# Output gate as sigmoid and product, norms within the next quarter, three pairs of banks, centre tap on ScalarE

**Profiler page.** One profiled execution on the slowest core, in us unless ns is written; L12 is line 12 of the kernel. 1 busy time (PEld: TensorE's weight loads), 2 busy tenths in 40 slices (PEclk: granted clock), 3 DMA queues, 4 the chain that ended last, 5 costly groups with the idle time before them and its releaser, 6 DMA issues.

```text
span 2356.7 us, 35915 instructions; the slowest of 8 cores (2344.4 to 2356.7 us)
## 1 busy us (share of the span) xinstructions
PE 2117.4 (90%) x12400; PEld 1005.1 (43%) x12400; DVE 1147.4 (49%) x1562; ACT 788.3 (33%) x1141; POOL 894.6 (38%) x929
## 2 busy tenths in 40 slices
PE   2587868999998999999988787799999999999997
PEld 1245433444443444444444453344444444444443
DVE  1668786793336212221366568678433721222226
ACT  2676735222224110011147683632222521001111
POOL 3558551794434230210146445259544400000011
PEclk8898989999999999999999898899999999999999
DMA  9364444224141453232263943612314022212213
GB/s 217 82 103 79 76 97 91 45 37 107 23 104 33 78 116 65 49 64 43 65 157 62 174 112 61 145 28 54 92 34 104 14 45 41 45 28 41 47 25 143
DMA packets 69664, 178.39 MB, mean 76 GB/s; under 512 B 31472, under 2 KB 44528, under 8 KB 60272
## 3 DMA queue, kind: packets, MB, share of 16 engines
q0 software_dynamic: 18544, 95.82, 24.4%
q1 hardware_dynamic: 50944, 80.28, 12.7%
HBM read 236.25 MB, written 35.65 MB: 115 GB/s over the span
## 4 chain that ended last, share of the span: by engine, by line
PE 75%; DVE 9%; issue 5%; ACT 5%; DMA 4%; SPq 1%; POOL 0%; DVEq 0%; ACTq 0%; POOLq 0%
PE ps L791 50%; PE ps L1187 13%; PE ps L1145 4%; PE ps L1127 3%; DMA wp<-wt 3%; DVE ntmp L770 1%; PE ps L688 1%; DVE sg_t L1717 1%; PE ps L883 1%; PE ps L1003 1%; DVE PT L1700 1%; SPq L2177 1%; DVE ring L1481 1%; ACT h L709 1%; PE ps L1118 1%
## 5 line engine op out<-in xcount | busy, mean ns | idle before, releaser
L791 PE MATMUL ps<-h,wp 128*128 128x512 bf16 x6272 | 1456.0, 387 | 93.2 <-POOL h L711 18.8
L791 PEld LDWEIGHTS ps<-h,wp 128*128 128x128 bf16 x6272 | 616.4, 99 | 858.1 <-issue 167.6
L1935 DVE TENSOR_TENSOR act<-ps,sil 128x512 bf16<-128x512 f32 x176 | 121.4, 691 | 483.6 <-PE ps L791 474.0
L607 POOL DMA_DIRECT2D wp<-wt x120 | 68.5, 571 | 688.8 <-PE ps L791 510.9
L1441 ACT ACTIVATE sil<-ps 128x512 f32<-128x512 f32 x176 | 104.6, 597 | 643.5 <-PE ps L791 643.4
L1187 PE MATMUL ps<-act,wp 128*128 128x512 bf16 x1408 | 305.5, 379 | 4.1 <-DVE act L1935 4.1
L1429 ACT ACTIVATE sg<-ps 128x512 f32<-128x512 f32 x256 | 152.9, 597 | 383.2 <-PE ps L791 365.1
L1875 DVE SCALAR_TENSOR_TENSOR x<-ps,mod,x 128x512 f32<-128x512 f32 x192 | 144.2, 751 | 241.5 <-PE ps L1187 194.1
L1187 PEld LDWEIGHTS ps<-act,wp 128*128 128x128 bf16 x1408 | 137.5, 98 | 171.1 <-issue 5.9
L1855 POOL TENSOR_TENSOR mt<-mt,pr 128x512 f32<-128x512 f32 x96 | 145.5, 1515 | 125.8 <-DVE pr L1830 124.0
L670 POOL TENSOR_TENSOR sq<-x 128x512 bf16<-128x512 f32 x80 | 92.8, 1177 | 158.7 <-DVE x L1875 90.7
(11 more groups left out here) (149 smaller groups left out, 2140.1 us busy)
## 6 DMA issues: line engine op xcount, KB each, us to landing
...
```

Of the source, the lines that this page charges most:

```text
L791: i = K.pe.e.matmul(K.ps[bank][:], lhsT=wt[:, off + kc * step:off + kc * step + 128], rhs=K.h[:, kc, GS[g]], start=(kc == 0), stop=(kc == ...
L1935: dve.e.tensor_tensor(out=K.ffa[:, jj, GS[g]], in0=K.ps[2 * (u % 2) + 1][:], in1=K.sil[u % 2][:], op=ALU.mult).then_inc(*S["fact"].up((l, ...
```

**Starting point.**

| what | us |
|---|---|
| runs shown | 2503.51, 2360.88, 2454.07 |
| their median | 2454.07 |
| profiled execution | 2357.88 |
| its span, slowest core (7) | 2356.7 |
| spans of the eight cores | 2344.4 to 2356.7 |
| granted clock of core 7, mean | 0.962 |

**Change tried.** It has five parts.

1. *Output gate.* The Silu of G at the end of step s becomes a Sigmoid in step s+1 (stage d), behind em, that signals gsig; VectorE multiplies it by G's bank behind the keys of stage a, and this product signals osilu.
2. *Norms within the next quarter.* Statistics stand behind the second unit; VectorE's normalisations of quarter g-1 between units 3 and 7 of quarter g; squares and affines are interleaved on ScalarE and GpSimd, and the two or three loads of weights that stood among the affines come behind squares and affines of the last quarter. The last quarter's norm is spread over the units 2 to 5 of up; in layer 1 it stands within step -2.
3. *Three pairs of banks.* Up turns through pairs of banks 0 to 5, down through four of them, the ones not held by the last units; waits name the single reader of a bank. Layer 1 starts with banks 0 and 1 marked as held by the last down units, and no other wait.
4. *Centre tap.* ScalarE writes the centre tap of C's filter.
5. *Load of wgb.* Group 2 of the bands is loaded ahead of the eight pu loads of channel 0. The signal "ones" becomes part of "zero".

The diff, cut to its core:

```diff
-WG_AT = {9: (2,), 11: (3,), 13: (4, 5), 15: (6, 7)}
+WG_AT = {11: (3,), 13: (4, 5), 15: (6, 7)}
...
+def norm_of(l, s):
+
+    if l == 0:
+        return s + 3 if s < 1 else None
+    return 3 if s == -2 else None
...
@@ pe_wo
-            if g and n == 3:
+            if g and n == 1:
                 pe_stat(K, (l, "f"), g - 1)
...
+def up_banks(hf, u):
+
+    return (((4, 5), (0, 1), (2, 3)), ((0, 1), (2, 3), (4, 5)))[hf][u % 3]
+
+
+def down_bank(hf, u):
+
+    return ((2, 3, 4, 5), (4, 5, 0, 1))[hf][u % 4]
...
@@ pe_ffn
-            b = 2 * (u % 2)
+            zg, zu = up_banks(hf, u)
             h_ready(K, pe, (l, "f"), g)
-            if u < 2:
+            if u >= 3:
+                pe.wait_ge(S["fact"], (l, hf) + F_ORDER[hf][u - 3])
+            elif u:
                 if hf:
-                    pe.wait_ge(S["x_ff"], (l, 0, KC - 1, 3))
+                    pe.wait_ge(S["x_ff"], (l, 0, KC - 1, 2 * u - 1))
                 else:
-                    pe.wait_ge(S["x_wo"], (l, KC - 1, 3))
-            else:
-                pe.wait_ge(S["fact"], (l, hf) + F_ORDER[hf][u - 2])
...
             else:
-                pe.wait_ge(S["fact"], (l, hf, 10, 3))
+                pe.wait_ge(S["fact"], (l, hf, 10, 1 + u // 2))
+            pe.wait_ge(S["fact"], (l, hf, 10, g))
...
@@ pe_program
-        if l:
-            pe.wait_ge(S["x_ff"], (l - 1, 1, KC - 1, 3))
-        K.last, K.used = ({}, []) if l else ({2: ("LN", (0, "m"), 3)}, [])
+        K.last, K.used = ({b: ("FF", l - 1) for b in (0, 1)}, [0, 1]) if l else ({2: ("LN", (0, "m"), 3)}, [])
...
+def act_centre(K, l, ch, g):
+    act, S = K.act, K.S
+    act.wait_ge(S["cu"], (l, ch, min(g + 1, 3)))
+    if ch * 4 + g >= 2:
+        act.wait_ge(S["uc"], (l,) + divmod(ch * 4 + g - 2, 4))
+    act.e.activation(out=K.accc[(ch * 4 + g) % 2][:], in_=K.ucp[:, 64 + g * GT:64 + (g + 1) * GT], func=AF.Copy, scale=cp(K, f"ccw{l}", ch * 3 + 1, 1)).then_inc(
+        *S["ccp"].up((l, ch, g, "centre")))
...
@@ act_step, behind em
+    if d is not None and second(d):
+        act.wait_ge(S["pg"], (l, d))
+        if d not in (4, 5):
+            act.wait_ge(S["ob"], (l, {12: 6, 13: 7}.get(d, d - 2)))
+        act.e.activation(out=K.sgl[d % 2][:], in_=K.ps[K.bank[("G", l, d)]][:], func=AF.Sigmoid).then_inc(*S["gsig"].up((l, d)))
...
@@ act_step, at its end
-    if c is not None and second(c):
-        act.wait_ge(S["pg"], (l, c))
-        if c not in (4, 5):
-            act.wait_ge(S["ob"], (l, {12: 6, 13: 7}.get(c, c - 2)))
-        act.e.activation(out=K.sgl[c % 2][:], in_=K.ps[K.bank[("G", l, c)]][:], func=AF.Silu).then_inc(*S["osilu"].up((l, c)))
...
@@ dve_fill_c
-        dve.e.tensor_scalar(out=acc[:], in0=u[:, 64:64 + GT], scalar1=cp(K, f"ccw{l}", ch * 3 + 1, 1), scalar2=0.0, op0=ALU.mult, op1=ALU.add).then_inc(*step())
-        before()
+        dve.wait_ge(S["ccp"], (l, ch, g, "centre"))
...
@@ dve_step, behind the keys
+    if d is not None and second(d):
+        dve.wait_ge(S["gsig"], (l, d))
+        dve.e.tensor_tensor(out=K.sgl[d % 2][:], in0=K.ps[K.bank[("G", l, d)]][:], in1=K.sgl[d % 2][:], op=ALU.mult).then_inc(*S["osilu"].up((l, d)))
...
@@ dve_quarters
-            if g and n >= 6:
-                dve_nt(K, tag, g - 1, [n - 6])
-            elif g >= 2:
-                dve_nt(K, tag, g - 2, [n + 2])
+            if g:
+                dve_nt(K, tag, g - 1, {3: (0,), 4: (1, 2), 5: (3,), 6: (4, 5), 7: (6, 7)}.get(n, ()))
...
-    dve_nt(K, tag, NG - 2, range(2, KC))
...
@@ dve_program
-                if hf == 0 and u == 2:
-                    dve_nt(K, (l, "f"), 3, range(KC))
+                if hf == 0 and 2 <= u < 6:
+                    dve_nt(K, (l, "f"), 3, (2 * u - 4, 2 * u - 3))
...
@@ sp_a_in
     if ch == 0:
         sp_wg_in(K, l, 1)
+        sp_wg_in(K, l, 2)
```

More of the change, by code:

```diff
@@ L755, in dve_nt @@
     norm_free(K, dve, tag)
-    dve.wait_ge(S["rstd"], (tag, g))
     for kc in kcs:
+        dve.wait_ge(S["rstd"], (tag, g))
         i = g * KC + kc
@@ L800, in bank_free @@
         return "au", rest
+    if what == "FF":
+        return "x_ff", (l, 1, KC - 1, 3)
     if what == "CX":
@@ L1059, in pe_step @@
         pe_F(K, l, f)
-    if l == 0 and s < 1:
-        pe_stat(K, (0, "m"), s + 3)
+    if norm_of(l, s) is not None:
+        pe_stat(K, (l, "m"), norm_of(l, s))
     if b is not None:
@@ L1183, in pe_ffn @@
             else:
-                pe.wait_ge(S["fact"], (l, hf, 10, 3))
+                pe.wait_ge(S["fact"], (l, hf, 10, 1 + u // 2))
+            pe.wait_ge(S["fact"], (l, hf, 10, g))
             for jj in range(11):
                 o = jj * 256 + (n % 2) * 128
-                i = pe.e.matmul(K.ps[u % 4][:], lhsT=wt[:, o:o + 128], rhs=K.ffa[:, jj, GS[g]], start=(jj == 0), stop=(jj == 10))
+                i = pe.e.matmul(K.ps[down_bank(hf, u)][:], lhsT=wt[:, o:o + 128], rhs=K.ffa[:, jj, GS[g]], start=(jj == 0), stop=(jj == 10))
             i.then_inc(*S["f2"].up((l, hf, n, g)))
             u += 1
-            if hf and g and n == 3:
+            if hf and g and n == 1:
                 pe_stat(K, after, g - 1)
@@ L1352, in act_step @@
                          bias=K.lbt[:, l, dr * 2 + p:dr * 2 + p + 1]).then_inc(*S["lnf"].up((l, f)))
-    if l == 0 and s < 1:
-        act_rstd(K, (0, "m"), s + 3)
+    if norm_of(l, s) is not None:
+        act_rstd(K, (l, "m"), norm_of(l, s))
     if d is not None and second(d):
@@ L1384, in act_step @@
                 *S["vtm"].up((l, i)))
-    if l == 0 and s < 1:
-        act_affines(K, (0, "m"), s + 3)
+    if norm_of(l, s) is not None:
+        act_affines(K, (l, "m"), norm_of(l, s))
     act_fill(K, l, s, 2)
@@ L1393, in act_quarters @@
     for g in range(1, NG):
+        square(K, K.act, "act", tag, g, 0)
         act_rstd(K, tag, g - 1)
-        act_squares(K, tag, g)
+        square(K, K.act, "act", tag, g, 3)
         if tag != ("o",):
-            act_affines(K, tag, g - 1)
+            for kc in (0, 1, 3):
+                affine(K, K.act, "act", tag, g - 1, kc)
+        square(K, K.act, "act", tag, g, 6)
+        if tag != ("o",):
+            for kc in (4, 6):
+                affine(K, K.act, "act", tag, g - 1, kc)
 def act_program(K):
@@ L1440, in act_program @@
                     act.wait_ge(S["fact"], (l, 0, 10, 3))
-                act.e.activation(out=K.sil[u % 2][:], in_=K.ps[2 * (u % 2)][:], func=AF.Silu).then_inc(*S["fsil"].up((l, hf, jj, g)))
+                act.e.activation(out=K.sil[u % 2][:], in_=K.ps[up_banks(hf, u)[0]][:], func=AF.Silu).then_inc(*S["fsil"].up((l, hf, jj, g)))
+                if hf == 0:
+                    for kc in {2: (0, 1), 3: (3,), 4: (4,), 5: (6,)}.get(u, ()):
+                        affine(K, act, "act", (l, "f"), 3, kc)
         act_quarters(K, (l + 1, "m") if l + 1 < L else ("o",))
@@ L1594, in dve_fill_c @@
         ch, g = C_OUT[n]
[L1595 removed]
+        dve.wait_ge(S["c1"], (l, ch, g, 4))
         dve.wait_ge(S["zcb"], (l, ch, g))
@@ L1728, in dve_step @@
             *S["ob"].up((l, d)))
-    if l == 0 and s < 1:
-        dve_nt(K, (0, "m"), s + 3, range(KC))
+    if norm_of(l, s) is not None:
+        dve_nt(K, (l, "m"), norm_of(l, s), range(KC))
     dve_fill(K, l, s, 1)
@@ L1864, in dve_quarter_x @@
         dve.wait_ge(S[f"xld{g}"], ("again", l))
-        c0, done, key = 16, "x_wo", (l, n, g)
+        c0, done, key, bank = 16, "x_wo", (l, n, g), u % 4
     else:
@@ L1873, in dve_quarter_x @@
             dve.wait_ge(S["x_wo"], (l, n, g))
-        c0, done, key = 40, "x_ff", (l, hf, n, g)
-    dve.e.scalar_tensor_tensor(out=K.x[:, g, n, :], in0=K.ps[u % 4][:], scalar=K.mod[:, l, c0 + n:c0 + n + 1], in1=K.x[:, g, n, :],
+        c0, done, key, bank = 40, "x_ff", (l, hf, n, g), down_bank(hf, u)
+    dve.e.scalar_tensor_tensor(out=K.x[:, g, n, :], in0=K.ps[bank][:], scalar=K.mod[:, l, c0 + n:c0 + n + 1], in1=K.x[:, g, n, :],
                                op0=ALU.mult, op1=ALU.add).then_inc(*S[done].up(key))
@@ L1922, in dve_program @@
             dve_step(K, l, s)
-            if l and s == -2:
-                dve_nt(K, (l, "m"), 3, range(KC))
         dve_gates(K, l)
@@ L2069, in pool_step @@
         pool_states(K, l, b)
-    if l == 0 and s < 1:
-        pool_affines(K, (0, "m"), s + 3)
+    if norm_of(l, s) is not None:
+        pool_affines(K, (l, "m"), norm_of(l, s))
+    if l == 0:
         if s < 0:
@@ L2093, in pool_quarters @@
 def pool_quarters(K, tag, loads=()):
+    gp = K.gp
+    loads = list(loads)
     pool_squares(K, tag, 0)
     for g in range(1, NG):
-        pool_squares(K, tag, g)
-        if tag != ("o",):
-            pool_affines(K, tag, g - 1, loads[2 * g - 4:2 * g - 2] if g > 1 else ())
+        for kc in (1, 2):
+            square(K, gp, "pool", tag, g, kc)
+        if g == 3 and loads:
+            pool_load(K, loads[0])
+        square(K, gp, "pool", tag, g, 4)
+        if tag != ("o",):
+            affine(K, gp, "pool", tag, g - 1, 2)
+        if g == 3 and loads:
+            pool_load(K, loads[1])
```

(9 more changed lines are left out.)

34 lines of the change are left out of this document (15 added, 19 removed).

**Outcome.** Run time stayed within half a per cent, down by 0.38%.

The changed kernel is faster by less than forecast: its ratio to the kernel before is 0.9962, 95% interval 0.9951 to 0.9973, about 9 us (6 to 12); the forecast was 14, to 2344, and gave 0.89 to a change within 2%. Its median is 2351.48 us, that of the kernel before on the same chip 2360.52. The profiled executions, 2357.88 before and 2351.48 after, differ by 6.4.

The account below looks back on a forecast made before the run. Time can be won only where TensorE stands still: mixer loops, starts of layer 1 and FFN, seams. Gains of -39.5 and losses of +25.2 give -14.3 from 2357.9, so 2344 us; own range 2332 to 2354, all cases 2318 to 2368.

Parts of the forecast that it names:

- seams: Six seams between up and down: first matmuls need no fresh evacuation, 1.0 us each, -6.0 us (0 to -6).
- case A: The forecast itself: FFN and seams give back their gaps, the gate costs as worked out; 2344 us, chance 0.51.
- wgb: Mixer A, layer 1: TensorE's wait for this load of filter bands goes, -4.4 us (0 to -4.4).
- rival D: Start of layer 1 gains nothing, from late weights or chains not starting with quarter 3: 2351 us, chance 0.18.
- start of layer 1: F without wait for x, quarter 3's norm earlier on VectorE: -7.1 us (0 to -8.2).
- The gate: Steps 7 to 9, both layers: F waits for VectorE's product, +16.0 us; slow clock at three of six, +4.1.
- Rival B: The gate's product costs nothing, F is not later in the end: 2324 us, chance 0.23.
- Rival C: Product holds back F at six places, F and convolution slow, 6.7 us each: 2364 us, chance 0.08.
- Up's start: Start of up in the FFN: TensorE's three gaps go, -7.2 us in each layer, -14.4 in all.
- taps: Mixer C: centre taps moved from VectorE to ScalarE, nine on the chain, -6.3 us (0 to -9.7).
- the tail ahead of the gates: End of the mixer: Sigmoid adds two table loads a layer on ScalarE, +5.1 us (0 to +5.1).
- the output's tail: After the last x: fewer output products left behind the last rstd on VectorE, -1.3 us (0 to -1.3).

Follow-up runs that it names:

- e1: Changed kernel with the output gate as before (Silu at the end of the step, no VectorE product): ratio to the kernel before 0.9865, profiled execution 2319.27 us.
- e3: Changed kernel with the gate's product ahead of em and keys in VectorE's step: ratio to the kernel before 0.9914.
- e4: Changed kernel with the gate's product of jobs 4 to 7 ahead of VectorE's last fill slot of the step before: ratio to the kernel before 0.9891.
- e10: Changed kernel with the gate's activation at its new place behind em, but as Silu and without VectorE's product: ratio to the kernel before 0.9827.
- e6: Changed kernel with two pairs of banks in up and the wait for the last x ahead of layer 1, norms as changed: ratio to the kernel before 1.0034.
- e9: Changed kernel with the norms placed as before, three pairs of banks kept: ratio to the kernel before 1.0032.
- e8: Changed kernel with the two buffers of keys zeroed at the start of layer 1 by VectorE, not GpSimd: no ratio, profiled execution 2347.87 us.
- e7: Changed kernel with the load of wgb group 2 behind the eight pu loads again: ratio to the kernel before 0.9991.

**Why the prediction was right in direction, and where its terms were off.**

- **The frame held, and the sum had luck.** TensorE was the bound except in four places and the seams, and each of them moved as forecast in sign; beside them only wo moved, +1.5 a layer, where nothing was forecast. 2351 lies in case A's own range, 2332 to 2354, near its upper end. The forecast was made of gains of 39.5 and losses of 25.2; by the table, with 2.8 for wgb, they were 44 and 38. So the sum is 8 us off because an error of 13 on the losses met one of 4.5 on the gains. 2351 is also the figure that rival D named, but not by D's mechanism: the start of layer 1 gave 4.1 us, not nothing.
- **The gate: the term that was mis-sized is the slow clock.** +16.0 and +4.1 were forecast; the six places cost 29 (18.3 + 10.6, e1). The mechanism was the right one, F behind VectorE's product, as e3, e4 and e10 show. The lateness was sized well: the six waits grew from 4.8 to 21.8 us, by 16.9, and at the three places that were worked out by 4.6, 3.1 and 1.2, where 4.35, 2.4 and 1.25 were forecast. The +4.1 was too small. It gave three F of six 1.36 each. F takes 3.57 us at the 1.2 GHz level and 1.89 at 2.4; in the profiled executions the F take 7.0 us more in all, and the 36 convolution matmuls behind each 2.0 more. By the medians over the eight cores the three are 16.5, 9.1 and 2.7, together 28 of the 29. Rival B (nothing) falls by e1. Rival C named this mechanism, with 6.7 us a place; it is 4.8. C's sign, F or convolution slow at all six places, is missed by one on the profiled core; on five of the eight cores F is slowed at that place as well.
- **Up's start: larger than forecast.** -7.2 was the sum of the gaps; the time fell by 11.3 and 10.3, less 1.5 that wo got longer. What the step left out is the clock behind a gap. The kernel before, TensorE behind the third gap:

```profile
761.02 7.35 PE L791 MATMUL ps<-h,wp 128*128 128x512 bf16 x21 [4.19 <-DVE act L1935]
```

21 matmuls took 7.35 us there; at 0.216 they take 4.5. That is 2.8 us of slow matmuls that went with the gap, and that the count of 72 matmuls up to 761.02 could not see; the first three of them, 1.44 us, stand in the earlier trace rows. That TensorE would need the norms and the banks both was not worked out; e6 and e9 show it, 4.3 and 6.9. The 1.5 that wo gets longer, twice, was not in the sum; e9 takes it back, so it belongs to the norms' places.
- **Start of layer 1: forecast -7.1, measured -4.1.** The working put the norm at rstd, and rstd came 7.6 us behind the last x, where 6.9 was worked out. The norm started 2.4 us later still: the working left out what stands ahead of it in VectorE's own order, k_t and the scan, and that k_t is slow (e8). The sign named for this step, a wait for sg_t under 2 us, did not show: it is 6.49, in place of 8.15. The late weights of rival D did show: F waits 1.12 for wp there, in place of 1.33 for x; the rest of D did not come, since nothing is given back between scans 0 and 7 of layer 1 (97.8 us, before 98.0).
- **Seams, wgb, taps, tail: within some 2 us of their terms.** Seams -7.1 against -6.0, taps -6.9 against -6.3 (7.3 when undone), the tail ahead of the gates 7.2 against 5.1 (e1), the output's tail -1.5 against -1.3. For wgb -4.4 was forecast, and in layer 1 the stretch from scan 8 to 11 is 2.8 shorter in e1 than before, though e7 gave 4.9. The 4.36 was read on the slowest core, where that wait was the longest of the eight; the median was 1.8. e7 undoes the load in a kernel that has the product, with waits of 2.6 to 6.2 us for wgb.
- **The range.** Its lower end as described, B with all taps and no added loads, adds up to 2324 - 3.4 - 5.1 = 2315, not 2318; nothing hangs on it.
- **Table loads.** The count fell from 123 to 111 on each core, as worked out, and the time did not follow it: e1 has 123 again and e10 has 115, and both are 32 us faster than the changed kernel. In the changed kernel an activation stands right behind its load (243.36 + 1.28, then 244.65), as in the earlier trace rows the load stands right behind an activation. The drain that the Trainium skill adds to each load ("ScalarE: Activation LUTs", section "What ACT_TABLE_LOAD costs") has no room between these rows.
